# Differential attention on TensorE: from 512-query steps in mixed array shapes to 256 x 256 units in 64-row halves

## The chip, the cores and the metric

The program runs on the 8 cores of one Trainium2 chip. Every core computes one batch element by itself; nothing is exchanged. The metric is the device time of the slowest core in microseconds (us). Engines: PE is TensorE (matrix products; PEld is its weight load), ACT is ScalarE, DVE is VectorE, POOL is GpSimd.

## What is computed

One decoder layer: RMSNorm, one input projection of width 4608, three groups of heads (mLSTM, differential attention, cross-attention to a memory), an output projection of width 1024, a residual and a last RMSNorm. Per core x is 4096 x 1024. The change touches the differential attention alone, with 4 heads, each of two maps with 64-wide queries and keys and 128-wide values:

```python
for j in range(S_ // Q_BLOCK):
    lo, hi = j * Q_BLOCK, (j + 1) * Q_BLOCK
    s = jnp.einsum('bhmqd,bhmkd->bhmqk', q[:, :, :, lo:hi], k[:, :, :, :hi]).astype(jnp.float32) * scale
    mask = jnp.arange(hi)[None, :] <= jnp.arange(lo, hi)[:, None]
    p = jax.nn.softmax(jnp.where(mask, s, -jnp.inf), axis=-1)
    pd = p[:, :, 0] - lam * p[:, :, 1]
    outs.append(jnp.einsum('bhqk,bhkd->bhqd', pd.astype(v.dtype), v[:, :, :hi]))
```

Its output is then RMS-normed per head and multiplied by a SiLU gate. Keys, queries, values and gate of a head are products of the normed input with 1024 x 128 slices of `w_in`.

## The kernel before, in words

Three stages follow each other: `mlstm_stage` (norms, transposes, mLSTM), `diff_stage`, and `tail_stage` (cross-attention, output projection, last norm). Only `diff_stage` and its call change.

PSUM has eight banks of 128 partitions x 512 f32, `ps[0]` to `ps[7]`. The normed input is held transposed in `hT` (8 chunks of 128 model columns x 4096 tokens). `diff_stage` runs one list, `STEPS`: head h, group g of 512 queries, block kb of 128 keys, kb up to 4g + 3 (causal), 576 steps in 32 groups. Step s on PE (the loop at the end of the tensor block):

- `scores(s)` (L1067): two products, one for each map. Query and key of map m lie on partitions 64m to 64m + 63, so each product uses one 64-row half of the array, and the two run beside each other, into banks 2(s mod 2) and the next. It first waits until the exponentials of step s - 2 have left these banks (`d_exp`).
- `values(s - 2)` (L1084): for each of 4 query blocks and 2 maps one product over 128 keys: weights are 128 x 128 exponentials from `ptb`, the moving operand is 128 x 129 of V with a column of ones, so that column 128 sums the softmax denominators. The 8 accumulators lie three to a bank in banks 4, 5, 6.
- `turn(n)` (L1093), once a group: four transposes of the finished output through bank 7.
- `project(i)` (L1045, and L1050 for values), every 4.5 steps: one job of the 128 (4 heads x 8 token blocks x key, query, value, gate) over all 8 chunks with 128 rows, into bank 7. The first 12 jobs stand ahead of step 0.

ACT does one exponential per step over both maps (L1140, 128 x 1024 at full width) and, after a gate job, a tanh (`gate`, L1129). DVE masks the diagonal 128 x 128 blocks (L1251), takes the outputs from banks 4 to 6 as each is finished (`take_o`, L1179), combines the maps (`combine`, L1184 to L1195), squares (L1203), normalises (L1214), evacuates jobs (`evacuate`, L1154 to L1167) and finishes a group (`finish`, L1221), all in the order of its loop. POOL takes the power -0.5 (L1019) and loads weights. On the diagonal (kb > 4g) `cut(s)` drops the query blocks that lie ahead of the keys, so a group ends with steps of 384, 256 and 128 queries. PE's loop:

```python
for s in range(LASTIT):
    if s < NS:
        scores(s)
    if LA <= s < NS + LA:
        values(s - LA)
    if s in TURN_AT:
        turn(TURN_AT[s])
    if s in JOB_AT:
        project(JOB_AT[s])
```

Of the kernel before, what the change touches and what calls it, by code (L numbers as in the profile page):

```python
# [8 lines left out]
F32 = mybir.dt.float32  # L9
# [7 lines left out]
NB = 8  # L17
NH = 4
# [6 lines left out]
def build_nc():  # L25
# [22 lines left out]
    with ExitStack() as top:  # L48
# [31 lines left out]
        diff_stage(nc, sbuf, sem, ps, psw, win_v, part, mask_bf, ident_bf, hT, ydT,  # L80
# [838 lines left out]
def diff_stage(nc, sbuf, sem, ps, psw, win_v, part, mask_bf, ident_bf, hT, ydT,  # L919
# [6 lines left out]
    LA, NP, NPRO, NQ = 2, 4, 12, 5  # L926
    STEPS = [(h, g, kb) for h in range(NH) for g in range(8) for kb in range(4 * g + 4)]
    NS = len(STEPS)
    START = [i for i, (h, g, kb) in enumerate(STEPS) if kb == 0]
    END = [i for i, (h, g, kb) in enumerate(STEPS) if kb == 4 * g + 3]  # L930
    NDIAG = [sum(kb >= 4 * g for h, g, kb in STEPS[:i]) for i in range(NS + 1)]
    JOBS = [(h, b, j) for h in range(NH) for b in range(NB) for j in range(4)]

    JOB_AT = {(9 * (i - NPRO)) // 2: i for i in range(NPRO, len(JOBS))}
    TURN = LA + 7
    TURN_AT = {e + TURN: n for n, e in enumerate(END)}
    LASTIT = NS + TURN + 2

    uses = [("job", i, (0, 1, 2, 3, 7)[i % 5]) for i in range(NPRO)]
    for s in range(LASTIT):  # L940
        if s in TURN_AT:
            uses.append(("turn", TURN_AT[s], 7))
        if s in JOB_AT:
            uses.append(("job", JOB_AT[s], 7))
    where = {(kind, i): (u, bank, sum(x[2] == bank for x in uses[:u])) for u, (kind, i, bank) in enumerate(uses)}

    def done(kind, i):
        return where[kind, i][0] + 1
# [4 lines left out]
    def nth(kind, i):  # L953
        return where[kind, i][2] + 1

    def cut(s):
        h, g, kb = STEPS[s]
        return max(0, kb - 4 * g) * 128

    with ExitStack() as es, nc.Block() as block:  # L960
# [8 lines left out]
        tz = sbuf(es, "tz", [128, 512], F32)  # L969
        junk = j64[:].bitcast(BF16)  # L970
# [57 lines left out]
        def _(pe):  # L1028
# [24 lines left out]

            def scores(s):
                h, g, kb = STEPS[s]
                if s >= 2:
                    pe.wait_ge(d_exp, s - 1)
                else:
                    for b in (2 * s, 2 * s + 1):
                        pe.wait_ge(d_rfree[b], sum(u[2] == b for u in uses))  # L1060
                if kb == 0:
                    for j in range(2):
                        ready("job", 32 * h + 4 * g + j)
                f = cut(s)
                for m in range(2):
                    r = slice(64 * m, 64 * m + 64)
                    x = pe.matmul(pair(s)[:, m, f:512], lhsT=keys(h, kb * 128, 128)[r, :],  # L1067
                                  rhs=qdb[(8 * h + g) % NQ][r, f:512], start=True, stop=True, skip_group_check=True)
                x.then_inc(d_qk, 1)

            def values(s):
                h, g, kb = STEPS[s]
                n = 8 * h + g
                if kb >= 4 * g:
                    pe.wait_ge(d_mask, NDIAG[s] + 1)
                else:
                    pe.wait_ge(d_exp, s + 1)
                if kb == 0:
                    ready("job", 32 * h + 4 * g + 2)
                for a in range(2 * (cut(s) // 128), 8):  # L1080
                    if kb == 0 and n >= 1 and a % 3 == 0:
                        pe.wait_ge(d_oev, 3 * (n - 1) + a // 3 + 1)
                    t, m = a // 2, a % 2
                    x = pe.matmul(ps[4 + a // 3][:, (a % 3) * 129:(a % 3 + 1) * 129],  # L1084
                                  lhsT=ptb[s % NP][:, m, t * 128:(t + 1) * 128], rhs=V1b[h % 2][:, kb, :],
                                  start=kb == 0 and a % 3 == 0, stop=kb == 4 * g + t, skip_group_check=True)
                x.then_inc(d_pv, 1)
# [21 lines left out]
            for s in range(LASTIT):  # L1109
                if s < NS:  # L1110
                    scores(s)
                if LA <= s < NS + LA:
                    values(s - LA)
                if s == TURN + NS - 1:
                    cross_ahead()
                if s in TURN_AT:
                    turn(TURN_AT[s])
                if s in JOB_AT:
                    project(JOB_AT[s])

        @block.scalar
        def _(act):
# [12 lines left out]
            for s in range(NS):  # L1135
                f = cut(s)
                act.wait_ge(d_qk, s + 1)
                if s >= NP:
                    act.wait_ge(d_pv, s - NP + 1)
                act.activation(out=ptb[s % NP][:, :, f:512], in_=pair(s)[:, :, f:512], func=AF.Exp).then_inc(d_exp, 1)  # L1140
                if s in JOB_AT:
                    gate(JOB_AT[s])

        @block.vector
        def _(dve):
# [24 lines left out]
            def take_o(s):  # L1170

                h, g, kb = STEPS[s]
                n, k = 8 * h + g, kb - 4 * g - 1
                dve.wait_ge(d_pv, s + 1)
                if k == 0 and n >= 1:
                    dve.wait_ge(d_od, 4 * n)
                    dve.wait_ge(d_c, 3 * n)
                a, w = 3 * k, (3 if k < 2 else 2)
                dve.tensor_copy(out=osb[:, a:a + w, :],  # L1179
                                in_=ps[4 + k][:, 0:129 * w].rearrange("p (a x) -> p a x", x=129)).then_inc(d_oev, 1)  # L1180

            def combine(n):
                dve.wait_ge(d_oev, 3 * n + 3)
# [14 lines left out]
            def squares(n):  # L1198
                for t in range(4):
                    dve.wait_ge(d_od, 4 * n + t + 1)  # L1200
                    if t >= 1 or n >= 1:
                        dve.wait_ge(d_ss, 5 * n + t)
                    dve.scalar_tensor_tensor(out=junk, in0=odb[:, t, :], scalar=1.0, in1=odb[:, t, :], op0=ALU.mult,  # L1203
# [39 lines left out]
            for s in range(LASTIT):  # L1243
                if LA <= s < NS + LA:
                    h, g, kb = STEPS[s - LA]
                    if kb >= 4 * g + 1:
                        take_o(s - LA)
                if s < NS and STEPS[s][2] >= 4 * STEPS[s][1]:
                    f = cut(s)
                    dve.wait_ge(d_exp, s + 1)  # L1250
                    dve.tensor_tensor(out=ptb[s % NP][:, :, f:f + 128], in0=ptb[s % NP][:, :, f:f + 128],  # L1251
                                      in1=mask_bf[:].unsqueeze(1).to_broadcast([128, 2, 128]), op=ALU.mult).then_inc(d_mask, 1)
                if s in TURN_AT:
                    finish(TURN_AT[s])
                if s in JOB_AT:
                    evacuate(JOB_AT[s])
                if s - LA - 1 in ends:
                    combine(ends[s - LA - 1])
                if s - LA - 2 in ends:
                    squares(ends[s - LA - 2])  # L1260
                if s - LA - 4 in ends:
                    normalise(ends[s - LA - 4])
# [364 lines left out]
```

## Time and profile before

| | us |
|---|---|
| median of 3 runs (1497.32 to 1555.5) | 1498.69 |
| the profiled execution | 1498.02 |
| its span on the slowest core (the others 1487.1 to 1493.0) | 1496.5 |
| PE busy in the span | 1372.6 (92%) |
| ACT busy | 924.9 (62%) |
| DVE busy | 766.4 (51%) |
| POOL busy | 315.6 (21%) |

The span runs from the first to the last instruction of a core; the execution's time is 1.5 us more. Busy means that at least one instruction of the engine is under way; on PE products overlap, and their ends are modelled, so PE's time is best read from the starts of successive rows.

### The profile page before, as it was taken

To read this page: it belongs to the slowest core of one execution; us is meant where nothing else is said; L and a number is where in the kernel's file an instruction comes from. 1 tells how busy PE (TensorE), PEld (TensorE's weight loads), DVE (VectorE), ACT (ScalarE), POOL (GpSimd) and SP (SyncE) were. 2 spreads that over 40 slices of the span, in tenths; PEclk is the share of its full clock that TensorE was granted. 3 is DMA by queue.
4 is the path that set the end of the run, shared out by engine and by line. 5 is a ranking of instruction groups with operands and counts; after the bars stand their busy time and mean duration, and the time that the engine had idled before them with its cause. 6 is when DMAs were issued, how large, how long until landed. Compare 5 with 4: busy or idle time off the path is not lost. (4 is left out here: it accounts for less than half of the span.)

```text
span 1496.5 us, 34814 instructions; the slowest of 8 cores (1487.1 to 1496.5 us)
## 1 busy us (share of the span) xinstructions
PE 1372.6 (92%) x11464; PEld 780.9 (52%) x11464; DVE 766.4 (51%) x2190; ACT 924.9 (62%) x1583; POOL 315.6 (21%) x464
## 2 busy tenths in 40 slices
PE   4899799988799999899998999989998999999997
PEld 2455455555455555555564655655554444444543
DVE  3554378898363332633326433264333656666664
ACT  3553588877267777576775767756787544445452
POOL 6641288888100000000010000010001100000000
PEclk9999799999899999999999999999999999999999
DMA  9961000031000003000030000030003714433323
GB/s 212 238 171 23 1 2 2 9 37 15 1 2 2 2 2 30 2 1 2 2 30 2 2 2 2 2 29 2 2 2 29 127 57 128 129 118 121 127 85 113
DMA packets 72571, 69.66 MB, mean 47 GB/s; under 512 B 30288, under 2 KB 64208, under 8 KB 72400
## 3 DMA queue, kind: packets, MB, share of 16 engines
q1 hardware_dynamic: 39120, 52.34, 11.1%
q0 software_dynamic: 33280, 15.10, 8.9%
q8 instruction: 100, 1.64, 0.5%
q14 instruction: 71, 0.58, 0.1%
HBM read 65.75 MB, written 16.78 MB: 55 GB/s over the span
## 5 line engine op out<-in xcount | busy, mean ns | idle before, releaser
L1140 ACT ACTIVATE pt<-psw 128x1024 bf16<-128x1024 f32 (+1 forms) x576 | 510.1, 963 | 182.0 <-PE psw L1067 179.3
L1084 PE MATMUL psw<-V,pt 128*128 128x129 bf16 x4224 | 343.3, 222 | 11.6 <-DVE osb L1179 6.2
L1084 PEld LDWEIGHTS psw<-V,pt 128*128 128x128 bf16 x4224 | 242.0, 98 | 136.2 <-issue 131.1
L1067 PE MATMUL psw<-qd,shared 64*128 64x512 bf16 (+3 forms) x1152 | 214.9, 367 | 5.8 <-ACT pt L1140 2.2
L1045 PE MATMUL psw<-hT,shared 128*128 128x512 bf16 x752 | 179.6, 383 | 9.7 <-PEq L171 6.1
L1019 POOL TENSOR_TENSOR dsm<-dsm,dmhalf 128x4 f32<-128x4 f32 x32 | 32.3, 1010 | 722.4 <-DVE dsm L1206 722.4
L370 PE MATMUL psw<-hT,wm_bf 128*128 128x512 bf16 x512 | 124.7, 387 | 2.9 <-ACT shared L646 2.6
L1382 PE MATMUL psw<-hT,shared 128*128 128x512 bf16 x496 | 119.1, 384 | 0.0
L1045 PEld LDWEIGHTS psw<-hT,shared 128*128 128x128 bf16 x752 | 69.8, 98 | 81.3 <-issue 14.9
L1067 PEld LDWEIGHTS psw<-qd,shared 64*128 64x128 bf16 x1152 | 59.4, 92 | 97.6 <-issue 50.5
L1251 DVE TENSOR_TENSOR pt<-pt,mask_bf 128x256 bf16<-128x256 bf16 x128 | 37.0, 289 | 102.8 <-ACT pt L1140 102.1
L1344 POOL TENSOR_TENSOR ss<-ss,omhalf 128x1 f32<-128x1 f32 x32 | 17.8, 557 | 307.9 <-ACT ss L1490 307.9
L1479 ACT ACTIVATE th<-psw 128x512 f32<-128x512 f32 x32 | 19.1, 597 | 94.4 <-PE psw L1382 94.4
L1382 PEld LDWEIGHTS psw<-hT,shared 128*128 128x128 bf16 x496 | 47.9, 99 | 53.1 <-issue 3.1
L370 PEld LDWEIGHTS psw<-hT,wm_bf 128*128 128x128 bf16 x512 | 47.3, 99 | 51.5 <-issue 7.6
L1050 PE MATMUL psw<-shared,hT 128*128 128x128 bf16 x992 | 64.6, 227 | 7.0 <-DVE ydT L1221 7.0
L1437 PE MATMUL psw<-shared,xmy 128*128 128x512 bf16 x256 | 66.6, 383 | 1.1 <-DVE yc L1536 1.1
L1167 DVE SCALAR_TENSOR_TENSOR ydT<-tz,psw 128x512 bf16<-128x512 f32 x32 | 22.0, 688 | 88.7 <-ACT tz L1129 88.7
L1437 PE MATMUL psw<-shared,ydT 128*128 128x512 bf16 x256 | 66.4, 382 | 0.0
L1437 PE MATMUL psw<-wo,yc 128*128 128x512 bf16 x256 | 65.7, 379 | 0.0
L1050 PEld LDWEIGHTS psw<-shared,hT 128*128 128x128 bf16 x992 | 60.7, 102 | 7.9 <-issue 7.4
L370 PE MATMUL psw<-wm_bf,hT 128*128 128x512 bf16 x256 | 62.2, 387 | 0.4 <-ACT zs L641 0.4
(208 smaller groups left out, 2072.8 us busy)
## 6 DMA issues: line engine op xcount, KB each, us to landing
hT<-x SPq DMA_DIRECT2D x32, 512.0 KB, 5.7
out<-hT SPq DMA_DIRECT2D x32, 512.0 KB, 3.3
shared<-w_in POOLq DMA_DIRECT2D x24, 256.0 KB, 7.6
kT<-x SPq DMA_DIRECT2D x9, 512.0 KB, 6.4
zs<-x SPq DMA_DIRECT2D x8, 512.0 KB, 6.3
scr<-x SPq DMA_DIRECT2D x8, 512.0 KB, 7.3
vc<-x SPq DMA_DIRECT2D x7, 512.0 KB, 7.0
shared<-w_kv POOLq DMA_DIRECT2D x8, 256.0 KB, 9.3
```

The source lines that it names most:

```text
L370: m = pe.matmul(o[:], lhsT=lhs(c), rhs=rhs(c), start=c == 0, stop=c == 7, skip_group_check=True)
L1019: pool.tensor_tensor(out=rstd(n), in0=rstd(n), in1=mhalf[:], op=ALU.pow).then_inc(d_pow, 1)
L1045: m = pe.matmul(o[:], lhsT=wd[:, c, :], rhs=hT[:, c, b * 512:(b + 1) * 512], start=c == 0, stop=c == 7, skip_group_check=True)
L1050: m = pe.matmul(o[:, tt * 128:(tt + 1) * 128], lhsT=hT[:, c, (4 * b + tt) * 128:(4 * b + tt + 1) * 128], rhs=wd[:, c, :], start=c == 0, st ...
L1067: x = pe.matmul(pair(s)[:, m, f:512], lhsT=keys(h, kb * 128, 128)[r, :], rhs=qdb[(8 * h + g) % NQ][r, f:512], start=True, stop=True, skip_ ...
L1084: x = pe.matmul(ps[4 + a // 3][:, (a % 3) * 129:(a % 3 + 1) * 129], lhsT=ptb[s % NP][:, m, t * 128:(t + 1) * 128], rhs=V1b[h % 2][:, kb, : ...
L1140: act.activation(out=ptb[s % NP][:, :, f:512], in_=pair(s)[:, :, f:512], func=AF.Exp).then_inc(d_exp, 1)
L1167: dve.scalar_tensor_tensor(out=ydT[:, h, cols], in0=tz[:], scalar=1.0, in1=o[:], op0=ALU.add, op1=ALU.mult).then_inc(free, 1)
L1251: dve.tensor_tensor(out=ptb[s % NP][:, :, f:f + 128], in0=ptb[s % NP][:, :, f:f + 128], in1=mask_bf[:].unsqueeze(1).to_broadcast([128, 2, ...
L1382: m = pe.matmul(o[:], lhsT=cross_weights(shared, h, j)[:, c, :], rhs=hT[:, c, cols(n)], start=c == 0, stop=c == 7, skip_group_check=True)
L1437: m = pe.matmul(ps[4 + half][:], lhsT=lhs, rhs=wout(c)[:, half * 512:(half + 1) * 512], start=c == 0, stop=c == 11, skip_group_check=True)
L1479: act.activation(out=thb[:], in_=ps[1][:], func=AF.Tanh, scale=0.5).then_inc(c_th, 1)
```

## The change

`STEPS` becomes `UNITS`: head, block sg of 256 queries, pair kp of 128-key blocks, 544 units. A unit has 4 score products of 256 columns, two after each other in each half of the array. Every product of the values takes 64 of the 128 keys, so it too uses one half of the array; a unit's value products are issued in two phases. In the first (iteration s = u + 2) the upper half of the keys serves one map and the lower half the other; in the second (s = u + 3) the maps change places. Each map has one bank for its outputs (4 and 5; 2 x 129 columns in use), and the second phase waits for the first on a semaphore of PE itself (`d_ph`). The rest of the diff:

- Jobs go in 58 pairs (key with query, value with gate), job a in one half of the array and job b in the other, into banks 6 and 7, then the other way round after a wait (`d_jp`). A pair is cut into six pieces of 3, 3, 2, 3, 3, 2 chunks in six successive iterations, and a pair starts every 8.5 units. Where an iteration starts a new query block, the piece goes ahead of `values(s - 2)`, otherwise behind it. The first 12 jobs stay whole, as before.
- A query block ends with unit kp = sg. Then `take_o` copies both banks, 2 x 129 columns each, and the first value product of the next block waits for both copies. The two halves of a 512-query group are combined, squared and normalised together as before.
- The diagonal unit drops the one 128 x 128 block ahead of the keys in its values alone; its scores and exponentials are whole. All 544 exponentials are 128 x 1024. The mask is one operation of 128 x 512 per diagonal unit in place of two of 128 x 256.
- Turns use bank 6 and are placed between pairs, 9 to 15 units after their group's end. The squares no longer wait for each other; `tz` lies in `cstt`.

```diff
-    STEPS = [(h, g, kb) for h in range(NH) for g in range(8) for kb in range(4 * g + 4)]
+    UNITS = [(h, sg, kp) for h in range(NH) for sg in range(16) for kp in range(sg + 1)]
+    PIECES = ((0, 0, 3), (0, 3, 6), (0, 6, 8), (1, 0, 3), (1, 3, 6), (1, 6, 8))
...
+            def half_product(i, rows, c, start, stop):
+                r = slice(64 * rows, 64 * rows + 64)
+                if j != 2:
+                    return pe.matmul(o[:], lhsT=wd[r, c, :], rhs=hT[r, c, b * 512:(b + 1) * 512], start=start, stop=stop,
...
+            def values(u, second, flip):
+                for i, t in ((0, 0), (0, 1), (1, 0), (1, 1)):
+                    if diag and (i, t) == (1, 0):
+                        continue
+                    for rows in range(2):
+                        m = rows ^ flip
+                        r = slice(64 * rows, 64 * rows + 64)
+                        x = pe.matmul(ps[4 + m][:, 129 * t:129 * (t + 1)],
+                                      lhsT=ptb[u % NP][r, m, 256 * i + 128 * t:256 * i + 128 * (t + 1)],
+                                      rhs=V1b[h % 2][r, 2 * kp + i, :], start=not second and kp == 0 and (i, t) == (0, 0),
+                                      stop=second and diag and i == t, skip_group_check=True)
+                x.then_inc(d_pv if second else d_ph, 1)
...
+                if kp == 0 and q >= 1:
+                    pe.wait_ge(d_oev, 2 * q)
...
-                if LA <= s < NS + LA:
-                    values(s - LA)
+                early = 2 <= s < NS + 2 and UNITS[s - 2][2] == 0
+                if 3 <= s < NS + 3:
+                    pe.wait_ge(d_ph, s - 2)
+                    values(s - 3, True, s % 2)
+                if early and s in PAIR_AT:
+                    pair_piece(*PAIR_AT[s])
+                if 2 <= s < NS + 2:
+                    values_ready(s - 2)
+                    values(s - 2, False, s % 2)
...
-                if s in JOB_AT:
-                    project(JOB_AT[s])
+                if not early and s in PAIR_AT:
+                    pair_piece(*PAIR_AT[s])
```

On PE, before, this is the start of a group and two steps on (L1084 values, L1067 scores):

```order
L1084 MATMUL psw<-V_0,pt 128x129 [waits d_exp,d_rfree0,d_oev]
L1084 MATMUL psw<-V_0,pt 128x129 x2
L1084 MATMUL psw<-V_0,pt 128x129 [waits d_oev]
L1084 MATMUL psw<-V_0,pt 128x129 x2
L1084 MATMUL psw<-V_0,pt 128x129 [waits d_oev]
L1084 MATMUL psw<-V_0,pt 128x129
L1067 MATMUL psw<-qd,shared 128x512 [waits d_exp]
L1067 MATMUL psw<-qd,shared 128x512
L1084 MATMUL psw<-V_0,pt 128x129 [waits d_exp]
L1084 MATMUL psw<-V_0,pt 128x129 x7
```

The three waits for `d_oev` are for three banks that DVE empties one after the other while the last diagonal steps still run. In the changed program, at the start of a query block without a piece (L1133 scores, L1147 values):

```order
L1133 MATMUL psw<-qd,shared 128x256 [waits d_exp]
L1133 MATMUL psw<-qd,shared 128x256 x3
L1147 MATMUL psw<-V_0,pt 128x129 [waits d_ph]
L1147 MATMUL psw<-V_0,pt 128x129 x5
L1147 MATMUL psw<-V_0,pt 128x129 [waits d_exp,d_oev]
L1147 MATMUL psw<-V_0,pt 128x129 x7
L1133 MATMUL psw<-qd,shared 128x256 [waits d_exp]
L1133 MATMUL psw<-qd,shared 128x256 x3
L1147 MATMUL psw<-V_0,pt 128x129 [waits d_ph]
L1147 MATMUL psw<-V_0,pt 128x129 x7
```

The six value products end the old block (second phase of a diagonal unit), and the very next product waits for the copies of what these six have just finished. With a piece, a job's chunks stand between (L1080 512 columns in one half, L1083 four of 128 in the other, for a pair of value and gate):

```order
L1147 MATMUL psw<-V_0,pt 128x129 [waits d_ph]
L1147 MATMUL psw<-V_0,pt 128x129 x5
L1080 MATMUL psw<-hT,shared 128x512 [waits d_jp]
L1083 MATMUL psw<-shared,hT 128x128 x4
L1080 MATMUL psw<-hT,shared 128x512
L1083 MATMUL psw<-shared,hT 128x128 x4
L1080 MATMUL psw<-hT,shared 128x512
L1083 MATMUL psw<-shared,hT 128x128 x4
L1147 MATMUL psw<-V_0,pt 128x129 [waits d_exp,d_rfree0,d_oev]
L1147 MATMUL psw<-V_0,pt 128x129 x7
```

Here three chunks moved in front of the waiting product.

## Rows read from the trace of the kernel before

**Rows 1.** Stage's busy us (count): PE, PEld, DVE, ACT, POOL; granted clock, DMA share, GB/s.
```profile
405.70:1150.00 744.30, 708.84 (x7125) 425.90 (x7126) 294.53 (x992) 524.39 (x605) 45.41 (x47) 0.99 0.07 7
```

**Rows 2.** PE's timeline, 700 to 712 us: start, length, line, operation, shapes, count.
```profile
700.23 0.39 PE L1067 MATMUL psw<-qd,shared 64*128 64x512 bf16 x2
700.55 0.63 PE L1084 MATMUL psw<-V,pt 128*128 128x129 bf16 x8
701.11 0.39 PE L1067 MATMUL psw<-qd,shared 64*128 64x512 bf16 x2
...
702.88 0.34 PE L1067 MATMUL psw<-qd,shared 64*128 64x384 bf16 x2
703.16 0.63 PE L1084 MATMUL psw<-V,pt 128*128 128x129 bf16 x8
703.62 1.95 PE L1050 MATMUL psw<-shared,hT 128*128 128x128 bf16 x32
705.51 0.28 PE L1067 MATMUL psw<-qd,shared 64*128 64x256 bf16 x2
705.72 0.63 PE L1084 MATMUL psw<-V,pt 128*128 128x129 bf16 x8
```

**Rows 3.** ACT's timeline where no job runs, 1131 to 1139 us.
```profile
1130.04 9.28 ACT L1140 ACTIVATE pt<-psw 128x1024 bf16<-128x1024 f32 x10
```

**Rows 4.** Groups by line and shape in the stage: busy us, mean ns, idle before, releasers.
```profile
L1140 ACT ACTIVATE pt<-psw 128x1024 bf16<-128x1024 f32 x480 | 455.9, 1035 | 120.0 <-PE psw L1067 119.3
L1084 PE MATMUL psw<-V,pt 128*128 128x129 bf16 x4224 | 343.3, 222 | 11.6 <-DVE osb L1179 6.2 <-DVE pt L1251 3.3
L1179 DVE COPY osb<-psw 128x258 f32<-128x258 f32 x32 | 13.5, 421 | 0.8
```

**Rows 5.** Timeline of core 7, full clock, 64-row products behind each other (two questions).
```profile
409.30 0.11 PEld L1067 LDWEIGHTS psw<-qd,shared 64*128 64x128 bf16 x4 [0.42 <-issue]
409.30 0.34 PE L1067 MATMUL psw<-qd,shared 64*128 64x384 bf16 x2
...
409.48 0.27 PE L1067 MATMUL psw<-qd,shared 64*128 64x256 bf16 x2
```

**Rows 6.** PE's timeline in the first stage: products of 8 columns, each with its weight load.
```profile
97.99 0.17 PE L538 MATMUL psw<-mg,shared 128*128 128x8 bf16 x1
98.02 0.17 PE L540 MATMUL psw<-mg,xmy 128*128 128x8 bf16 x1
98.04 0.17 PE L538 MATMUL psw<-mg,shared 128*128 128x8 bf16 x1
```

**Rows 7.** PE's timeline: four products of 256 columns; sixteen of 512.
```profile
1165.75 0.60 PE L1401 MATMUL psw<-kmT,qc 128*128 128x256 bf16 x4
...
1166.63 3.62 PE L1382 MATMUL psw<-hT,shared 128*128 128x512 bf16 x16
```

**Rows 8.** Timeline at the start of the second head, 592 to 612 us.
```profile
591.90 0.39 PE L1067 MATMUL psw<-qd,shared 64*128 64x512 bf16 x2
...
592.45 1.02 ACT L1140 ACTIVATE pt<-psw 128x1024 bf16<-128x1024 f32 x1 [0.39 <-PE psw L1067]
...
597.15 1.14 DVE L1195 SCALAR_TENSOR_TENSOR odb<-osb,dsm 128x128 f32<-128x128 f32 x4 [0.25 <-DVE dsm L1188]
...
600.85 0.56 DVE L1179 COPY osb<-psw 128x387 f32<-128x387 f32 x1
...
601.56 0.33 PE L1084 MATMUL psw<-V,pt 128*128 128x129 bf16 x3 [1.33 <-DVE osb L1179]
...
602.49 0.27 PE L1084 MATMUL psw<-V,pt 128*128 128x129 bf16 x2 [0.60 <-DVE osb L1179]
...
607.70 3.09 PE L1050 MATMUL psw<-shared,hT 128*128 128x128 bf16 x32 [2.11 <-DVE ydT L1221]
```

**Rows 9.** Timeline, 649 to 651 us: a copy of outputs behind the products that end them.
```profile
649.10 0.50 PE L1084 MATMUL psw<-V,pt 128*128 128x129 bf16 x6
...
649.84 0.56 DVE L1179 COPY osb<-psw 128x387 f32<-128x387 f32 x1 [0.33 <-PE psw L1084]
```

More of the change, by code:

```diff
@@ L934, in diff_stage @@
[L934 to L939, printed above, removed]
+    d_ph, d_jp = sem("d_ph"), sem("d_jp")
+    NP, NPRO, NQ = 4, 12, 5
+    UNITS = [(h, sg, kp) for h in range(NH) for sg in range(16) for kp in range(sg + 1)]
+    NS = len(UNITS)
+    START = [i for i, (h, sg, kp) in enumerate(UNITS) if kp == 0 and sg % 2 == 0]
@@ new lines, in diff_stage @@
+    PAIR_END = {p: s for s, (p, i) in PAIR_AT.items() if i == len(PIECES) - 1}
+    LASTIT = max(TURN_AT) + 1
+    for p, s in PAIR_END.items():
+        assert s < START[p // 2] + (2 if p % 2 else 0)
+    for s, n in TURN_AT.items():
+        assert s <= END[n] + 20 and (n < NH * NB - 1 or s >= NS + 3)
+    where, rot, banks = {}, 0, [0] * 8
+    for i in range(NPRO):
+        b = (0, 1, 2, 3, 7)[i % 5]
+        rot, banks[b] = rot + 1, banks[b] + 1
+        where["job", i] = (rot, b, banks[b])
@@ L940, in diff_stage @@
+    PRO_BANKS = list(banks)
     for s in range(LASTIT):
         if s in TURN_AT:
-            uses.append(("turn", TURN_AT[s], 7))
-        if s in JOB_AT:
-            uses.append(("job", JOB_AT[s], 7))
-    where = {(kind, i): (u, bank, sum(x[2] == bank for x in uses[:u])) for u, (kind, i, bank) in enumerate(uses)}
+            rot, banks[6] = rot + 1, banks[6] + 1
+            where["turn", TURN_AT[s]] = (rot, 6, banks[6])
+        if s in PAIR_AT and PAIR_AT[s][1] == len(PIECES) - 1:
+            rot += 2
+            for i in range(2):
+                banks[6 + i] += 1
+                where["job", 2 * PAIR_AT[s][0] + i] = (rot, 6 + i, banks[6 + i])
@@ L1059, in scores @@
                     for b in (2 * s, 2 * s + 1):
-                        pe.wait_ge(d_rfree[b], sum(u[2] == b for u in uses))
-                if kb == 0:
+                        pe.wait_ge(d_rfree[b], PRO_BANKS[b])
+                if s == START[n]:
                     for j in range(2):
[L1063 to L1068, printed above, removed]
@@ L1069, in scores @@
-                x.then_inc(d_qk, 1)
[L1071 to L1075, printed above, removed]
-                else:
[L1077 to L1087, printed above, removed]
+                        ready("job", 4 * n + j)
@@ L1139, in _ @@
                     act.wait_ge(d_pv, s - NP + 1)
[L1140 to L1142 removed]
+                act.activation(out=ptb[s % NP][:], in_=pair(s), func=AF.Exp).then_inc(d_exp, 1)
+                if s in PAIR_AT and PAIR_END[PAIR_AT[s][0]] == s:
+                    gate(2 * PAIR_AT[s][0] + 1)
         @block.vector
```

148 lines of the change are left out of this document (102 added, 46 removed).

## The prediction
> **What bounds the kernel now.** I read three views in turn. First, the busy time by stretch: the change lives between 405.7 and 1150.0 us, 744.3 us in which PE is busy 708.8, ACT 524.4 and DVE 294.5 [rows 1]. PE is the bound. But busy overlaps, so the second view, PE's timeline, tells what it is busy with [rows 2]. Scores of 512 columns start at 700.23, the values at 700.55, the next scores at 701.11: a step is 0.88 us. Take it apart by the column counts. From scores to values it takes 0.32 us at 512 columns, 0.28 at 384, 0.21 at 256: 128 columns are worth 0.054, and some 0.10 stays at any width. Eight value products run 703.16 to 703.62 when a job follows (0.46, or 0.057 each), but 0.56 when scores follow: again 0.10 more. The job's 32 products of 0.056 should take 1.79, and scores come 1.89 after its start: 0.10 once more. So each change between 64-row and 128-row products costs PE 0.10 us, and a change of bank, operand or line alone (values to job) costs nothing. A step has two: 0.20 of its 0.88 us.
>
> Third, ACT: ten exponentials of 1024 follow each other without a gap in 9.28 us [rows 3]; with 1.035 for one [rows 4] that is (9.28 - 1.035)/9 = 0.916 us apart. That is just above PE's 0.88: ACT bounds the steps without a job, PE those with one (1.73 to 1.79 us on top). ACT then idles; its 120.0 us of waits for scores [rows 4] are that.
>
> **What the change takes and adds.** Do two halves really cost no more than one whole? The score pair shows that two 64-row products run beside each other: both together end within 0.39 us [rows 2]. For a stream of pairs one place bears witness, on core 7, where two score pairs follow each other without a wait [rows 5]. Four half loads are through 0.11 us after 409.30, the second pair's too, while the first pair (384 columns) is still running in both halves; the second pair starts at 409.48. That is 0.174 to 0.18 for 0.16 of columns, far from 0.16 + 0.10. The remaining 0.01 to 0.02 I take as an effect of the first product after a change: the first spacing of eight values comes out so too (0.63 length less 0.222 for the last leaves 0.41 for seven spacings, 0.058 each, against 0.057 inside). And whole loads with 8-column products start 0.025 apart [rows 6], so two loads with two products need 0.05, under the 0.057 of a value product. I take a pair of halves at the price of one whole product of the same width.
>
> Streams of a unit: two score pairs of 256 columns, (0.60 - 0.278)/3 = 0.109 each by four products of that width (their mean length 0.278; a 64-row one of 256 columns reads 0.27) [rows 7, 5], 0.218; eight value pairs of 0.057, 0.456; together 0.674 without a change of shape. A diagonal unit has six value pairs: 0.560. Sum 480 x 0.674 + 64 x 0.560 = 359.3 us. Jobs: 58 pairs x 16 chunks x 0.216 (sixteen products in 3.62 us, (3.62 - 0.38)/15) [rows 7] = 200.4, and 29 value jobs with four products of 0.057 per chunk, 0.228 in place of 0.216, add 5.6: 206.0. The 32 turns keep 128 rows: four transposes at 0.056 and two changes at 0.10, 13.6. Streams: 578.9 us.
>
> Now the waits.
>
> - *ACT's pace.* 348 of the 544 iterations hold a piece of 2 or 3 chunks and last 1.11 or 1.32 us, above ACT's 0.916. The 196 others need 0.674 of PE. The first after each of the 58 pairs can run ahead; the other 138 come at ACT's 0.916, because scores wait for the exponential two units back: 138 x 0.242 = 33.4.
> - *PE's wait for itself* (`d_ph`). No row shows one. The last value product ends 0.222 after its start [rows 4], and a released product starts 0.15 after the end that it waited for (copy 600.85 + 0.56, values 601.56) [rows 8]: 0.37, of which 0.057 + 0.218 of own work cover 0.275. 0.094 is left where no piece stands between; bounds 0 and 0.25. Where ACT sets the pace it is hidden; 58 first iterations and 45 that have their piece early: 103 x 0.094 = 9.7.
> - *The two output banks.* This is the new wait. Before, three banks were emptied one after the other under the last diagonal steps, 6.2 us of waiting in all [rows 4]. Now the first product of a query block needs both copies of what has just ended. From the last product's start: 0.222 to its end, 0.24 to the copy (649.60 to 649.84) [rows 9], 0.76 for two copies (0.421 each [rows 4], overlapping by 0.08 as four operations of 0.347 in 1.14 us do [rows 8]), 0.15 to PE: 1.37, less 0.057: 1.3 us. What is queued behind it on PE is the next unit's scores, so ACT runs dry too. There are 63 such places; 21 have three chunks in front (0.65 left), 24 two (0.87), 18 nothing (1.3, of which 0.24 is already ACT's pace above). 13.7 + 20.9 + 19.1 = 53.7.
> - *DVE's order at the start of a head.* Blocks of 1, 2, 3 units end there, and copies queue behind combine, squares and normalise. Before, the same place cost 1.33 + 0.60 + 2.11 = 4.0 us [rows 8]. With twice the block ends I take 4.0 again, beside the plain waits: 4 x 4.0 = 16.0. Bounds 0 and 40.
> - *Diagonal masks* that no piece covers: 10 x 0.4 = 4.0. *Tanh on ACT* behind a pair's end: 29 of 0.6, of which 0.2 shows: 6.0.
>
> Waits: 33.4 + 9.7 + 53.7 + 16.0 + 4.0 + 6.0 = 122.8. The stage becomes 578.9 + 122.8 = 701.7 in place of 744.3: 42.6 less. The rest of the program is untouched, no transfer moves ahead of another, and the last group's way out (combine, squares, power, normalise, turn) keeps its order. The profiled execution took 1498.0 us, the median 1498.7, so they stand for each other: 1498.0 - 42.6 = 1455.4, say 1455. Of the 113 us of shape changes that go (two in each of 576 steps, less what ACT's pace hid), over half is given back at the output banks and to ACT.
>
> **A rule that speaks against it.** Rows 5 show half loads done under the products of their own halves, in one place. The Trainium skill, "TensorE: Matmul & The Clock Gate", Part 3 (packing small matmuls), says of packed tiles that a weight load overlaps with products in flight only when it goes to other rows. By that rule each half would load only after its own product; it is the first rival below, and the trace so far disagrees with it.
>
> **Rivals.**
>
> 1. *A pair of halves costs more than a whole, since each half's weights wait for that half's product.* Place: every value, score and job pair, 4224 + 1088 + 928 + 1392 (the short value-job products) = 7632. Price: at least the 0.025 us of a load [rows 6], 191 us, less 32 that ACT's pace covers anyway: 1455 + 159 = 1614, slower. It decides from about 0.010 us a pair, where 76 us are lost, 32 of them hidden. Against it: rows 5. For it: that is a single place, with 64-row loads of one pair ahead and no stream.
> 2. *Pairs of value and gate do not overlap*, because four short products cannot end before the long one that started ahead of them in the other half. No row shows unequal products side by side. Price: 29 x 16 x 0.216 = 100 us at most: 1555, slower.
> 3. *The output banks wait longer*: DVE is late with other work at each block end, not only at heads. One more microsecond at 63 places: 1518, within 2%. For it: DVE works strictly in order and has evacuations of 0.69 us and waits for tanh in its list. Against it: it is busy 40% of the stage [rows 1], and a pair's end is kept away from block ends.
> 4. *The change does not do what it says*: the 0.10 us belongs to any turn from scores to values. 544 x 2 x 0.10 = 109, some 10 of it hidden: 1554. Against it: values to job costs nothing [rows 2], and score pair to score pair 0.02 [rows 5].
> 5. *The waits hide in each other*: ACT catches up during the bank waits, PE's own wait is free, the heads cost nothing extra. 1455 - 55 = 1400.
>
> **How the numbers follow.** My forecast has 0.58, with a range of its own of 1410 to 1500; rival 5 has 0.12, rival 3 0.12, rivals 1 and 2 0.07 each, rival 4 0.04. The range 1395 to 1535 takes in the forecast, 5 and 3, and leaves out most of 1, 2 and 4. Faster by over 2% (about what a measurement tells) is below 1469: three quarters of the forecast and rival 5, 0.56. Within 2%: the rest of the forecast and most of rival 3, 0.23. Slower: rivals 1, 2, 4 and the edge of 3, 0.21.
>
> **What would show it.** Right: in the new profile value pairs start 0.057 apart with two products within 0.01, values follow scores after 0.22, chunks of key and query come every 0.216, of value and gate every 0.23; PE idles before the first value product of a block, released by the copies, about 1.3 us where no piece stands and 0.65 to 0.87 where one does; exponentials without a piece come at 0.916; the stage is near 700 us. Wrong: value pairs at 0.07 or more (rival 1), 0.38 to 0.44 per value chunk (rival 2), 2 us and more before each block (rival 3), 0.32 from scores of 2 x 256 to values (rival 4), or a lower granted clock in the stage than the 0.99 of before.

## The result, and the profile after

The changed kernel takes 1480.65 us (median) against 1498.69. In some executions the cores of one die show a lower granted clock than the others and the time is longer; such ones (1526.3 and 1653.9 us here, 1555.5 of before) are left out of the ratios and times below. The ratio is 0.9875, 95% interval 0.9857 to 0.9892. That is 18 us faster where 43 were forecast: the sign is right and the time lies in the stated range, but 25 us of the gain are missing, and by the bound of 2% it counts as no change. The profiled execution took 1480.65 us; its slowest core has a span of 1479.1.

The stage first (the columns of [rows 1], then four stretches of 10 us in it, all on the slowest core, 5):

```profile
405.35:1138.43 733.08, 643.27 (x13997) 529.63 (x13998) 278.24 (x958) 552.79 (x573) 45.42 (x47) 0.97 0.07 9
590.00:600.00 10.00, 6.99 (x125) 4.37 (x123) 6.28 (x27) 5.18 (x6) 1.03 (x1) 1.00 0.01 2
600.00:610.00 10.00, 6.07 (x105) 4.90 (x101) 7.08 (x29) 4.91 (x5) 1.01 (x1) 0.72 0.02 4
...
740.00:750.00 10.00, 9.85 (x260) 9.42 (x259) 4.24 (x19) 8.67 (x10) 4.52 (x5) 1.00 0.44 38
750.00:760.00 10.00, 4.29 (x65) 3.42 (x61) 2.21 (x4) 3.49 (x5) 0.00 (x0) 0.73 0.80 74
```

PE is busy for 643.3 us where it was 708.8, and idle for 90 where it was 35. The stage is shorter by only 11.2 us on this core (on the others it is 719.3 to 729.5 us long, before 741.7 to 744.5); the rest of the 18 us is that the slowest core of before needed 346.5 us behind its stage, against 340.7 here and 340.0 to 345.6 on the other cores of before. At the mean of the eight cores the stage is 18.1 us shorter (743.6 before, 725.5 here). Two stretches stand out: at the start of the second head (600 to 610) and at 750 to 760 PE is idle for long, and its granted clock is 0.72 and 0.73 where the stretch ahead of each has 1.00. Note the DMA share of 0.44 and 0.80 in the last two.

Are the streams as forecast? PE's timeline at the place of [rows 2] (value and gate, then key and query):

```profile
700.49 0.38 PE L1133 MATMUL psw<-qd,shared 64*128 64x256 bf16 x4
700.71 0.62 PE L1147 MATMUL psw<-V,pt 64*128 64x129 bf16 x16
701.17 0.38 PE L1080 MATMUL psw<-hT,shared 64*128 64x512 bf16 x1
701.17 0.38 PE L1083 MATMUL psw<-shared,hT 64*128 64x128 bf16 x4
701.39 0.38 PE L1080 MATMUL psw<-hT,shared 64*128 64x512 bf16 x1
...
703.09 0.37 PE L1147 MATMUL psw<-V,pt 64*128 64x129 bf16 x6
...
704.49 0.41 PE L1147 MATMUL psw<-V,pt 64*128 64x129 bf16 x8 [0.37 <-DVE osb L1261]
...
709.51 0.64 PE L1147 MATMUL psw<-V,pt 64*128 64x129 bf16 x16
709.99 0.82 PE L1080 MATMUL psw<-hT,shared 64*128 64x512 bf16 x6
710.63 0.40 PE L1133 MATMUL psw<-qd,shared 64*128 64x256 bf16 x4
...
717.51 0.40 PE L1133 MATMUL psw<-qd,shared 64*128 64x256 bf16 x4
717.84 0.58 PE L1147 MATMUL psw<-V,pt 64*128 64x129 bf16 x14
...
720.63 0.41 PE L1147 MATMUL psw<-V,pt 64*128 64x129 bf16 x8 [1.18 <-DVE osb L1261]
```

They are. Values follow scores after 0.22 us. Sixteen value halves take 0.46 (700.71 to 701.17), eight pairs of 0.0575. Three chunks of key and query take 0.64 (709.99 to 710.63, 0.213 each). Of value and gate, one product of 512 columns and four of 128 start together at 701.17, and the next chunk comes at 701.39: they do run side by side. From 717.51 to 717.84 it takes 0.33, which is PE's wait for itself, 0.11 over the 0.22. A block of queries opens at 704.49 and 720.63 with the wait for the output banks, 0.37 with a piece in front and 1.18 without. The groups by form over the stage, beside [rows 4]:

```profile
L1222 ACT ACTIVATE pt<-psw 128x1024 bf16<-128x1024 f32 x544 | 541.3, 1029 | 179.8 <-PE psw L1133 167.9 <-PE psw L1147 6.7
L1147 PE MATMUL psw<-V,pt 64*128 64x129 bf16 x8448 | 366.4, 221 | 66.0 <-DVE osb L1261 62.0 <-issue 3.4 <-DVE pt L1331 0.2
L1133 PE MATMUL psw<-qd,shared 64*128 64x256 bf16 x2176 | 225.4, 276 | 16.5 <-issue 6.8 <-ACT pt L1222 4.4 <-DVE ydT L1249 1.9
L1261 DVE COPY osb<-psw 128x258 f32<-128x258 f32 x126 | 47.7, 420 | 98.3 <-PE psw L1147 97.5 <-DVE odb L1277 0.5
```

PE idles 62.0 us in 63 waits for the output banks. This idle time counts from the end of the last product, while the forecast counts from start to start: so counted the wait at 720.63 is 1.35 (719.11 plus three pairs is 719.28), and the 63 waits are worth 73.2. And a releaser stands here that PE did not have before: "issue", 3.4 and 6.8 us, in which PE waits for no semaphore that the trace shows. Here is the longest (PE, ACT and POOL in the merged timeline):

```profile
743.72 3.56 POOL L1023 DMA_DIRECT2D shared<-w_in  x4
...
749.46 0.64 PE L1147 MATMUL psw<-V,pt 64*128 64x129 bf16 x16
...
749.92 0.28 PE L1133 MATMUL psw<-qd,shared 64*128 64x256 bf16 x2
750.13 1.02 ACT L1222 ACTIVATE pt<-psw 128x1024 bf16<-128x1024 f32 x1
...
755.91 0.40 PE L1133 MATMUL psw<-qd,shared 64*128 64x256 bf16 x2 [5.71 <-issue]
```

Two of the four products of one `scores` call run at 749.92, the other two, which wait for nothing, at 755.91. Meanwhile the four loads of the next head's weights run (`load`, 256 KB each). The DMA queues between 735 and 765 us (packets, MB, share of the 16 engines):

```profile
q0 software_dynamic: 4160, 1.05, 40.6%
q8 instruction: 4, 0.07, 0.9%
```

Instructions come by DMA too, and the changed program moves more of them: the profile's page counts 156 packets and 2.56 MB in queue q8 where before has 100 and 1.64, while PE's products rose from 11464 to 18336. All eight cores have such stands near units 118 and 254, the two places of those loads (1.0 to 5.7 us); elsewhere none is over 0.94.

Now the ledger. For each product that starts while the granted clock is at the lower of its two levels (1.2 and 2.4 GHz), the price of the clock is estimated as its columns (half of them for a 64-row product, since two run side by side) at 1/1.2 - 1/2.4 ns. (For sixteen value halves that gives 0.43 us; experiment 4 shows such a row with 1.08 in place of 0.62.) Microseconds, after:

| core | stage | time at 1.2 GHz | its price | idle at no semaphore | what is left |
|---|---|---|---|---|---|
| 0 | 719.3 | 30.7 | 13.2 | 5.1 | 701.0 |
| 4 | 728.8 | 41.0 | 18.6 | 9.4 | 700.8 |
| 5 | 733.1 | 51.2 | 22.0 | 10.3 | 700.8 |
| 7 | 719.3 | 30.7 | 12.8 | 4.0 | 702.5 |

The other four cores leave 701.7 to 702.2. So the two deductions range from 17 to 32 us over the cores, and what is left stays within 2. At the mean of the eight, 725.5 is 701.6, 17.2 for the clock and 6.7 at no semaphore. The forecast's sum was 701.7. Before, the price of the clock was 5.7 to 8.6 us and the idle time at no semaphore nil. So the theory to test: the sum was right for a PE at full clock that always has instructions, and two things that it has no term for took 17 to 32 us of the stage. The rivals: half products cost as much as wholes after all and something else made up for it; the waits in 701 are not what the sum says; the stands have another cause than the loads.

### The profile page after: what moved, and what is told of

Its sections match the earlier page's. It is cut to its first block and busy times, and to the rows that moved or that the text cites. A ratio compares the mean times of both kernels' runs of the same rounds, so it can differ in the third digit from the quotient of the medians.

```text
span 1479.1 us, 48745 instructions; the slowest of 8 cores (1462.2 to 1479.1 us)
## 1 busy us (share of the span) xinstructions
PE 1301.6 (88%) x18336; PEld 882.5 (60%) x18336; DVE 750.1 (51%) x2158; ACT 954.2 (65%) x1551; POOL 315.1 (21%) x464
## 3 DMA queue, kind: packets, MB, share of 16 engines
q1 hardware_dynamic: 39120, 52.34, 11.2%
q8 instruction: 156, 2.56, 0.7%
## 5 line engine op out<-in xcount | busy, mean ns | idle before, releaser
L1222 ACT ACTIVATE pt<-psw 128x1024 bf16<-128x1024 f32 x544 | 541.3, 1029 | 179.8 <-PE psw L1133 167.9
L1147 PE MATMUL psw<-V,pt 64*128 64x129 bf16 x8448 | 366.4, 221 | 66.0 <-DVE osb L1261 62.0
L1147 PEld LDWEIGHTS psw<-V,pt 64*128 64x128 bf16 x8448 | 304.4, 96 | 114.2 <-issue 109.3
L1080 PE MATMUL psw<-hT,shared 64*128 64x512 bf16 x1392 | 263.1, 380 | 7.0 <-DVE qd L1241 3.4
L1133 PE MATMUL psw<-qd,shared 64*128 64x256 bf16 x2176 | 225.4, 276 | 16.5 <-issue 6.8
L1133 PEld LDWEIGHTS psw<-qd,shared 64*128 64x128 bf16 x2176 | 111.8, 95 | 62.6 <-issue 30.6
L1083 PE MATMUL psw<-shared,hT 64*128 64x128 bf16 x1856 | 134.4, 219 | 0.0
L1463 PE MATMUL psw<-hT,shared 128*128 128x512 bf16 x496 | 118.0, 382 | 0.0
L1083 PEld LDWEIGHTS psw<-shared,hT 64*128 64x128 bf16 x1856 | 112.1, 95 | 0.0
L1080 PEld LDWEIGHTS psw<-hT,shared 64*128 64x128 bf16 x1392 | 82.5, 94 | 22.2 <-issue 10.1
L1463 PEld LDWEIGHTS psw<-hT,shared 128*128 128x128 bf16 x496 | 47.6, 99 | 52.2 <-issue 1.6
## 6 DMA issues: line engine op xcount, KB each, us to landing
shared<-w_kv POOLq DMA_DIRECT2D x8, 256.0 KB, 10.2
```

The lines of the kernel that those rows point to most:

```text
L1080: return pe.matmul(o[:], lhsT=wd[r, c, :], rhs=hT[r, c, b * 512:(b + 1) * 512], start=start, stop=stop, skip_group_check=True)
L1083: m = pe.matmul(o[:, tt * 128:(tt + 1) * 128], lhsT=hT[r, c, (4 * b + tt) * 128:(4 * b + tt + 1) * 128], rhs=wd[r, c, :], start=start and ...
L1133: x = pe.matmul(pair(s)[:, m, 256 * i:256 * (i + 1)], lhsT=keys(h, (2 * kp + i) * 128, 128)[r, :], rhs=qdb[n % NQ][r, f:f + 256], start=Tr ...
L1147: x = pe.matmul(ps[4 + m][:, 129 * t:129 * (t + 1)], lhsT=ptb[u % NP][r, m, 256 * i + 128 * t:256 * i + 128 * (t + 1)], rhs=V1b[h % 2][r, ...
L1222: act.activation(out=ptb[s % NP][:], in_=pair(s), func=AF.Exp).then_inc(d_exp, 1)
L1463: m = pe.matmul(o[:], lhsT=cross_weights(shared, h, j)[:, c, :], rhs=hT[:, c, cols(n)], start=c == 0, stop=c == 7, skip_group_check=True)
```

## The experiments

All are edits of the changed kernel. Its own times, 1477.9 to 1480.65, are the yardstick.

**1. Whole job products (e1_whole).** Scores and values stay in halves, jobs are done as before in 128-row products, in the same pieces at the same places.

```diff
-                r = slice(64 * rows, 64 * rows + 64)
+                r = slice(0, 128) if rows is None else slice(64 * rows, 64 * rows + 64)
...
                 for c in range(c0, c1):
-                    if not swapped:
...
+                    m = half_product(b if swapped else a, None, c, c == 0, c == 7)
```

> The changed kernel with one part undone: the 58 pairs of jobs run as whole 128-row products (job a in the first three pieces, job b in the last three), everything else as changed. Streams have the same columns, so only the changes of shape come back: two in each of 348 iterations with a piece. Theory (a change between 64-row and 128-row products costs PE 0.10 us, a pair of halves costs what a whole product costs): 348 x 2 x 0.10 = 70 us, of which some 9 lie in the 45 bank waits that have their piece in front: the stage is 55 to 70 us longer, about 1540 us. Rival (the 0.10 us is not the change of shape, or halves in pairs are dearer than wholes and eat the gain): less than 20 us longer, or shorter, 1460 to 1500 us.

Measured: 1524.5 to 1542.6 us, median 1526.1, some 46 above the changed kernel, less than the 55 to 70 that I expected of the stage but far from the rival's 20. The ratio to before is 1.0149 (1.0073 to 1.0226), slower, if not surely by 2%. What the ledger leaves is 751.4 to 754.1 us, 51 to 52 more, with 6 to 7 us less at the banks. PE's timeline shows where:

```profile
708.62 0.62 PE L1137 MATMUL psw<-V,pt 64*128 64x129 bf16 x16
709.17 0.82 PE L1080 MATMUL psw<-hT,shared 128*128 128x512 bf16 x3
709.93 0.39 PE L1123 MATMUL psw<-qd,shared 64*128 64x256 bf16 x4
```

Values to a whole chunk take 0.55 where 0.46 stands in the changed kernel, and three chunks to the scores 0.76 where 0.64 does: 0.09 and 0.12 for the two changes of shape. There are 348 pieces with two changes each: (51.5 + 7)/696 = 0.084 us. The 0.10 us belongs to the change between 64 and 128 rows, and the jobs' part alone turns the gain into a loss.

**2. Loads one at a time (e2_spread).** The four loads of a head's weights are issued behind groups 6, 7, 9 and 10 (and 14, 15, 17, 18 for the next head) instead of all behind 6 (14).

```diff
-                for j, off in enumerate(DIFF_OFF):
+                for off in (DIFF_OFF[j],):
...
-                if n in (6, 14):
-                    load(2 + n // 8)
+                if n in LOAD_AT:
+                    load(*LOAD_AT[n])
```

> The changed kernel with the four weight loads of head 2 (and of head 3) issued one at a time behind the powers of groups 6, 7, 9, 10 (14, 15, 17, 18) instead of all four at group 6 (14); they are still long ahead of their first use. Theory (PE, which now takes twice the instructions, runs dry because its next block of instructions waits behind 1 MB of weights on the transfer engines): the two idle stretches of PE without a semaphore in units 118 and 254 (1.0 to 5.7 us each on every core, 4 to 10 us a core in all) fall below 1 us each, the half clock behind them goes too, and the slowest core gains 5 to 12 us: about 1472 us. Rival (these stretches belong to that place of the program, not to the loads): the same idle stretches, within 2 us of 1480.

Measured: 1475.3 and 1471.7 us, ratio 0.9776 (0.9681 to 0.9870). Idle time at no semaphore falls from 4.0 to 10.3 us a core to 1.3 to 4.8; the stands at units 118 and 254 are gone on three cores, and at most 1.1 us on the others. What is left stays at 701.6 to 703.7. The clock's price stays too (14.2 to 19.6 us, mean 17.7), against my expectation: most of it does not come from the stands. The times are 3 to 9 us below the changed kernel's, the stage 2.9 at the mean of the cores, where I expected 5 to 12.

**3. No loads (e8_noload).** The weights of heads 2 and 3 are not loaded; those heads use the weights of heads 0 and 1.

```diff
-                if n in (6, 14):
-                    load(2 + n // 8)
...
-                        pe.wait_ge(d_w[h % 2][j], 16 * (h // 2 + 1))
+                        pe.wait_ge(d_w[h % 2][j], 16)
```

> The changed kernel without the loads of the weights of heads 2 and 3, whose heads then use those of heads 0 and 1; the loads for the next stage stay. Theory (PE stands without instructions because the weight transfers hold up the transfer of its own instructions): the stands at units 118 and 254 (1.0 to 5.7 us each, 4.0 to 10.3 us on a core) are gone on every core, so that idle time that ends at no semaphore is under 1.5 us, and the stage is 5 to 9 us shorter than the changed kernel's. Rival (PE runs out of instructions there for another reason, a place in its program for example): the stands stay within 30% of what they were.

Measured: 1471.4 us in a single run. At units 118 and 254 no core shows more than 0.18 us. The stretches of 740 to 760 on core 5:

```profile
740.00:750.00 10.00, 9.92 (x245) 9.02 (x240) 3.23 (x8) 8.68 (x10) 0.24 (x1) 1.00 0.02 4
750.00:760.00 10.00, 9.11 (x189) 6.58 (x187) 2.26 (x5) 7.68 (x9) 0.00 (x0) 1.00 0.01 2
```

PE is busy 9.1 of the 10 us where it was 4.3, at a clock of 1.00 instead of 0.73. The stage is 716.0 to 722.2 us long, at the median of the cores 6 us shorter. In all, 1.2 to 3.4 us at no semaphore are left (I expected under 1.5): seven cores have 0.25 to 2.2 us near unit 531, where the loads for the next stage run, and every core has four pauses of some 0.25. The stands at 118 and 254 come from the loads. Are they waits for instructions? The DMA queues of core 5 between 743 and 753 us, first in the changed kernel, then here:

```profile
q0 software_dynamic: 2584, 0.65, 77.2%
```

```profile
q8 instruction: 2, 0.03, 1.4%
```

Without the loads two packets of instructions (16 KB each) start in these 10 us, at 743.99 and 749.06. With the loads there is none: the packet behind that of 742.82 starts at 753.44, and PE, which stands since 750.20, goes on at 755.91. The same holds for all 18 stands of 1.0 us and more on the eight cores: each ends 2.2 to 3.0 us after such a packet has started, while the packets of the stage start 5.8 to 6.0 us apart (median of each core). That fits a PE that stands for its next instructions and leaves little else, though the record of a packet names no engine. When a packet was asked for, and what holds it back in the queues, no row tells.

**4. Work in the waits (e3_fill).** Where no piece stands in front of a block's first values, PE does 4 to 14 pairs of products of 512 columns into the job banks, whose results nobody reads.

```diff
+                for c in range({3: 14, 5: 6}.get(UNITS[s - 2][1], 4)):
+                    for rows in range(2):
+                        r = slice(64 * rows, 64 * rows + 64)
+                        pe.matmul(ps[6 + rows][:], lhsT=hT[r, 0, 0:128], rhs=hT[r, 1, 0:512], start=True, stop=True,
+                                  skip_group_check=True)
...
+                if early and s >= 3 and s not in PAIR_AT:
+                    fill(s)
```

> The changed kernel with products added that compute nothing of use: at each start of a query block that has no piece, 4 pairs of 64-row products of 512 columns into banks 6 and 7 while PE waits for the copies (14 pairs at the fourth block of a head, 6 at the sixth, where the wait was 3.9 and 1.7 to 1.9 us). No wait of the kernel is taken away. Theory (PE's idle stretches at the starts of heads bring the granted clock to half, and 13 to 22 us of the stage are lost by products at half clock): the half-clock time in the stage falls from 31 to 51 us to under 20, the stage gets 6 to 12 us shorter, about 1471 us. Rival (the clock falls for another reason, or costs nothing since PE waits anyway): half-clock time within 20% of before, time the same or up to 5 us longer.

Measured: 1477.2 and 1474.7 us. Compare the head's start, first in the changed kernel, then here, each a piece of PE's timeline:

```profile
601.42 0.35 PE L1147 MATMUL psw<-V,pt 64*128 64x129 bf16 x6
605.68 0.62 PE L1147 MATMUL psw<-V,pt 64*128 64x129 bf16 x8 [3.90 <-DVE osb L1261]
...
607.17 1.08 PE L1147 MATMUL psw<-V,pt 64*128 64x129 bf16 x16
```

```profile
600.97 3.20 PE L1174 MATMUL psw<-hT 64*128 64x512 bf16 x28 [0.24 <-DVE qd L1255]
604.62 0.41 PE L1147 MATMUL psw<-V,pt 64*128 64x129 bf16 x8 [0.46 <-DVE osb L1275]
...
605.52 0.62 PE L1147 MATMUL psw<-V,pt 64*128 64x129 bf16 x16
```

Behind the wait of 3.90 us sixteen value halves last 1.08 us, with the wait filled 0.62. The granted clock of 600 to 610 is 0.72 in the one (above) and here:

```profile
600.00:610.00 10.00, 8.99 (x163) 6.44 (x158) 6.55 (x28) 5.54 (x7) 1.01 (x1) 1.00 0.01 3
```

Time at 1.2 GHz falls from 30.7 to 51.2 us a core to 10.2 to 17.1, its price from 12.8 to 22.0 us to 4.7 to 7.6. So it is PE's standing idle at the block starts that lowers the clock, and products whose results nobody reads keep it. The gain is small, 3 us of the stage at the mean of the cores where I expected 6 to 12, because what is left rises from 701 to 707.4 to 709.5: the filler takes time of its own, and on core 5 PE now waits 8.5 us ahead of it until VectorE has emptied the job banks.

**5. Real work in the waits (e4_pieces).** The pairs of jobs come up to 8 units earlier, and a pair's last piece is held back by up to three iterations to the start of a block: 57 of 63 blocks have a piece in front of their first values, instead of 45.

```diff
-        elif s >= free_at and npair < 2 * NH * NB and 2 * s >= 17 * (npair - NPRO // 2):
...
+        elif s >= free_at and npair < 2 * NH * NB and 2 * s >= 17 * (npair - NPRO // 2) - LEAD:
+            at = [s + i for i in range(len(PIECES))]
+            if not any(x in STARTS for x in at[-1:]):
+                late = [x for x in range(at[-1] + 1, at[-1] + 4) if x in STARTS]
+                if late:
+                    at[-1] = late[0]
```

> The changed kernel with another placing of the pieces: a pair may start 8 units earlier, and its last piece is held back by up to 3 iterations when a query block starts there, so that 57 of the 63 block starts have a piece in front of the waiting product in place of 45. Theory (each uncovered block start costs PE about 0.65 us more than a covered one): 12 x 0.65 = 8 us of bank waits go, from 62 to about 54, and with less half clock the time falls by 8 to 14 us, to about 1469. Rival (what PE gains there it waits for ACT's exponentials one unit later): waits for copies fall, waits for exponentials grow by as much, time within 3 us of 1480.

Measured: 1455.8 to 1473.5 us, median 1459.2, ratio 0.9696 (0.9632 to 0.9761), faster. (The runs of before beside it reach 1516.7 us, which flatters the ratio; experiment 6 has the surer one.) The value products' group, on the slowest core (6):

```profile
L1154 PE MATMUL psw<-V,pt 64*128 64x129 bf16 x8448 | 364.2, 219 | 50.8 <-DVE osb L1268 48.4 <-DVE pt L1338 1.8
```

Bank waits fall from 59.5 to 62.1 us a core to 46.1 to 48.6, the clock's price to 4.8 to 10.5, what is left to 691.8 to 695.2. Covered waits so pay twice: at the mean of the cores what is left falls by 8 us (part of the 14 us at the banks turns up in waits for VectorE's evacuations), the clock's price by 10 and the idle time at no semaphore by 2, together the 21 us by which the stage is shorter (725.5 to 704.6). The median time falls by some 21. That is more than the 8 to 14 expected: 14 us of bank waits went where 8 were forecast, and the rival falls.

**6. Both (e5_pieces_spread).** The edits of e4_pieces and e2_spread together.

> The pieces of the pairs early and held back to the starts of rows, together with the weights of a head loaded one at a time. Theory (two causes apart: PE without instructions beside the loads, and PE's waits for output banks with the half clock that follows): the gains add up, so about 5 us below the version with the pieces alone, 1451 to 1455 us; idle time of PE that ends at no semaphore under 4 us on every core, bank waits 45 to 49 us. Rival (the loads only fill time that the clock or the banks would take anyway): no lower than the pieces alone, 1456 to 1461 us, with what the loads leave reappearing as bank waits over 50 us or half clock over 25 us.

Measured: 1455.8 to 1459.3 us, median 1459.0, ratio 0.9746 (0.9732 to 0.9760), faster than before, but the same as e4_pieces (median 1459.2). Idle time at no semaphore is 1.7 us or less on six cores (at most 4.2), bank waits are 46.6 to 49.0, the clock's price 6.4 to 9.3. The gains do not add up, so my theory missed, and on time the rival holds: once the pieces cover the block starts, the loads cost nothing that can be measured. But what the rival expected to reappear does not (bank waits under 50, time at 1.2 GHz 13.7 to 20.5 us): at the mean of the cores idle time at no semaphore is 2.6 us less than in e4_pieces, the clock's price 1.2 more and the stage 1.4 shorter, too little for the times to tell.

**7. VectorE's order (e6_order).** Squares and normalisation three iterations later, with a second buffer for the combined output; turns three later.

```diff
-                if s - 6 in ends:
-                    normalise(ends[s - 6])
+                if s - 9 in ends:
+                    normalise(ends[s - 9])
...
-                if s - 4 in ends:
-                    squares(ends[s - 4])
+                if s - 7 in ends:
+                    squares(ends[s - 7])
```

> The changed kernel with VectorE's squares and normalisation three iterations later, and the turns with them, so that at the start of a head two of the four things that stand in VectorE's queue ahead of the copy of a finished row (squares 1.27 us, normalisation 0.87 us) stand behind it. Theory (the long bank waits are the queue in front of the copy): the wait of 3.90 us at the third row of heads 1 to 3 falls to 1.8 to 2.2 us and the 2.98 us of head 0 to about 1.7, the bank waits of the stage from 62.0 to 50 to 56 us, half clock falls too because it is these waits that it follows, the time 6 to 14 us below the changed kernel's 1478 to 1481. Rival (the copy waits for the bank's own last product, or the combination alone is the bound): bank waits stay at 60 to 63 us and the time within 3 us of it.

Measured: 1480.5 to 1486.2 us, ratio 0.9907 (0.9889 to 0.9925); bank waits 64.1 to 66.8 us. My theory missed. Two waits of core 5 near the start of the second head, PE and VectorE:

```profile
595.95 0.41 PE L1146 MATMUL psw<-V,pt 64*128 64x129 bf16 x8 [3.10 <-DVE osb L1260]
...
608.91 0.28 DVE L1287 SCALAR_TENSOR_TENSOR odn<-odb 128x128 bf16<-128x128 f32 x1
...
610.19 0.76 DVE L1260 COPY osb<-psw 128x258 f32<-128x258 f32 x2
...
611.09 0.62 PE L1146 MATMUL psw<-V,pt 64*128 64x129 bf16 x8 [2.46 <-DVE osb L1260]
```

The long wait lost 0.8 us, about what the normalisation takes (0.87). The squares did not go: the first group of a head ends three units behind the last group of the head before, so a delay of three put that group's squares exactly where the first group's had been. And the squares of the head's second group, from 608.91, now stand in front of the copy at 610.19, for which PE waits 2.46 us; in the changed kernel this block waits 1.73. The experiment doesn't tell whether a better order would help.

**8. All three (e7_all).** As e5_pieces_spread with the order of e6_order; a pair gives way to the last turn of a head.

> All three: pieces at the starts of rows (54 of 63 here, because the last turn of a head goes ahead of a pair), weights one at a time, squares and normalisation later. Theory: 1442 to 1450 us, bank waits 38 to 44 us, half clock under 20 us on every core. Rival (the head's start is bound by the chain of copies and combinations whatever their order): 1451 to 1456 us, as the pieces and the spread loads without it, bank waits 45 to 49 us.

Measured: 1468.9 to 1471.8 us, ratio 0.9824 (0.9810 to 0.9838), 11 us worse than e5_pieces_spread: bank waits 58.3 to 59.7 us and 30.7 to 44.4 us at 1.2 GHz. Neither theory nor rival holds. The waits move to other blocks. At heads 2 to 4 (means of the cores) the fourth block's wait is at most 1.5 us where e5_pieces_spread has at least 2.1, but the fifth's is 3.5 in place of 1.0, the seventh's 1.2 in place of 0.2 or less, and the eighth's at least 1.8 in place of 0.7. With the waits the lower clock is back. Three block starts fewer have a piece here, so the order need not be the whole cause.

## Why the forecast was off

By its own steps:

- *The 0.10 us is the change of shape*: right (values after scores at 0.22, and experiment 1, 0.084 to 0.12). Rival 4 falls.
- *A pair of halves costs one whole*: right to a per cent. 0.0575 a value pair for 0.057, 0.213 to 0.216 a chunk. Rival 1 (1614 us) falls: the sixteen halves at 700.71, each with a load of 94 to 96 ns for its own half, come 0.0575 a pair. The rule of the Trainium skill ("TensorE: Matmul & The Clock Gate", Part 3, packing small matmuls) that a packed tile's weight load overlaps only with products on other rows is not what this trace shows; the measurement decides.
- *Value and gate overlap*: right, and cheaper than taken: 0.215 a chunk in place of 0.228, since four short products run under the long one. 29 x 16 x 0.013 = 6 us less. Rival 2 falls.
- *ACT's pace*: right. Twelve exponentials from 1125.81 on follow each other in 11.10 us, (11.10 - 1.029)/11 = 0.916 apart.
- *PE's wait for itself*: 0.11 at the place shown, 0.094 forecast.
- *Output banks and heads*: 53.7 + 16.0 = 69.7 forecast, 73.2 measured from start to start (62.0 of idle time). 1.35 without a piece for 1.3 (720.63); 0.58 with three chunks for 0.65 (704.49, where six value halves from 703.09 on and the chunks would have ended at 703.91); long at heads (3.90 of idle time). Mis-sized by 3.5, to the bad. Rival 3 falls, and rival 5, as the waits are there in full.
- *Masks and job banks*: 4.0 forecast for masks, 0.2 measured. Waits until VectorE has emptied a job bank or a turn's, 8.8 us on core 5 (`qd` 3.4, `ydT` 5.4), are not in the sum. That these errors cancel, so that 701 to 702 is left where 701.7 was forecast, is in part luck.
- *The step that failed*: "701.7 in place of 744.3". The sum is made of durations at full clock, and it was set against a stage that itself held some 6 us of half clock; and it took for granted that PE finds its next instruction. On core 5 these two, 22.0 and 10.3 us, lie on top of 700.8; at the mean of the cores, 17.2 and 6.7 on top of 701.6. The forecast had both at nothing. "The rest of the program is untouched, no transfer moves ahead of another" was true and not enough: the same loads met a program with 1.6 times as many products in less time. The prediction named a lower clock as a sign of error, but gave it no price, though the new waits at block starts, its largest new term, were just what could lower it.

The first omission is shown: filling the waits brings the clock back (experiments 4 and 5); its price in us is the ledger's estimate. The second is shown too (2 and 3): without the loads the stands are gone. That they are waits for instructions rests on the packets of experiment 3. With pieces in front of the blocks the kernel takes 1459 us, near the 1455 that the forecast gave to the change itself; but that version has shorter bank waits too, so this is no late proof of the number. Open stay the pauses of 0.25 us at four units, and whether another order of VectorE's queue would shorten the heads.

## What to carry over

Give a new wait on PE two prices: the wait, and the products behind it at half clock; look at the granted clock of the rows around the waits that are already there. When a change multiplies instructions, look for the places where large loads run beside them. And idle time is better covered by moving real work into it than by filler: here 21 us of the stage against 3.

## What was not expected of the hardware

- PE stood for 1.0 to 5.7 us without any semaphore to wait for, at each of two places on every core, while four transfers of 256 KB ran; with one transfer at a time 1.1 at most, without them 0.18. Each stand ended 2.2 to 3.0 us after a packet of 16 KB in the instruction queue had started.
- The granted clock, 0.72 over 600 to 610 us, fell to its lower level (1.2 GHz) at PE's wait of 3.90 us, and sixteen value halves then took 1.08 us in place of 0.62 to 0.66. With products in that wait the granted clock of the same 10 us was 1.00.
- Four 64-row products of 128 columns in one half and one of 512 in the other start at the same time and are followed after 0.213 to 0.217 us by the next such group.
